# A recurrent layer's output projection with tokens on partitions, finished token tile by token tile

**Trace summary.** How to read it: one execution, slowest core, us unless ns; L and a number is a source line. 1 busy time by engine, 2 the same in 40 slices (tenths; PEclk the granted TensorE clock), 3 DMA queues, 4 the chain that set the end, 5 groups by cost and what they waited for, 6 DMA issues and landing times.

```text
span 2263.2 us, 26695 instructions
## 1 busy us (share of the span) xinstructions
PE 2208.3 (98%) x10574; PEld 1782.7 (79%) x10574; DVE 1205.7 (53%) x1991; ACT 817.8 (36%) x1363; POOL 490.4 (22%) x335
## 2 busy tenths in 40 slices
PE   8999999999999999999999999999998979999999
PEld 7778887787888888877768888888776857877877
DVE  4655457565744443355557444433888675443443
ACT  4334333335323222234443322222487323323322
POOL 2532334240511011123334011021111141100100
PEclk9999999999999999999999999999999999999999
DMA  4222224121233333332222333333232322322322
GB/s 156 84 59 82 80 80 127 60 75 56 86 101 93 101 95 94 102 103 85 85 66 85 101 93 101 95 95 101 91 96 84 94 70 84 89 79 79 93 75 84
DMA packets 87898, 201.45 MB, mean 89 GB/s; under 512 B 7736, under 2 KB 46904, under 8 KB 87776
## 3 DMA queue, kind: packets, MB, share of 16 engines
q1 hardware_dynamic: 83184, 189.62, 27.5%
q10 hardware_dynamic: 4592, 10.13, 1.4%
HBM read 197.54 MB, written 2.18 MB: 88 GB/s over the span
## 4 chain that ended last, share of the span: by engine, by line
PE 89%; DVE 6%; ACT 2%; issue 2%; POOL 1%; DMA 1%; SPq 0%; ACTq 0%; DVEq 0%; POOLq 0%
PE PS L573 52%; PE PS L619 5%; PE PS L621 5%; PE PS L620 5%; PE PS L644 2%; PE PS L645 2%; PE PS L646 2%; PE PS L1113 2%; PE PS L715 1%; PE PS L701 1%; PE PS L691 1%; PE PS L960 1%; PE PS L939 1%; PE PS L949 1%; PE PS L1106 1%
## 5 line engine op out<-in xcount | busy, mean ns | idle before, releaser
L1781 DVE TENSOR_TENSOR WL<-WR,WH 128x1024 fp32r<-128x1024 f32 x353 | 469.5, 1336 | 712.8 <-ACT WH L1161 712.3
L1161 ACT ACTIVATE WH<-WR 128x1024 fp32r<-128x1024 f32 x353 | 370.8, 1056 | 688.1 <-DMA WR<-in_ws 671.5
L573 PE MATMUL PS<-XH,WH 128*128 128x512 f32 x1024 | 403.4, 394 | 19.4 <-ACT XH L1170 12.5
L573 PE MATMUL PS<-XL,WH 128*128 128x512 f32 x1024 | 399.8, 390 | 0.0
L573 PE MATMUL PS<-XH,WL 128*128 128x512 f32 x1024 | 399.7, 390 | 0.0
L573 PEld LDWEIGHTS PS<-XH,WH 128*128 128x128 f32 x1024 | 193.1, 189 | 64.2 <-issue 14.4
L573 PEld LDWEIGHTS PS<-XL,WH 128*128 128x128 f32 x1024 | 193.1, 189 | 41.3 <-issue 1.4
L573 PEld LDWEIGHTS PS<-XH,WL 128*128 128x128 f32 x1024 | 193.0, 188 | 40.3
L619 PE MATMUL PS<-XH,WH 128*128 128x512 f32 x544 | 222.3, 409 | 2.3 <-ACT A_V L1288 1.6
L621 PE MATMUL PS<-XH,WL 128*128 128x512 f32 x544 | 213.7, 393 | 0.0
L620 PE MATMUL PS<-XL,WH 128*128 128x512 f32 x544 | 213.1, 392 | 0.0
(11 more groups left out here) (336 smaller groups left out, 3736.4 us busy)
## 6 DMA issues: line engine op xcount, KB each, us to landing
WR<-in_ws SPq DMA_DIRECT2D x281, 512.0 KB, 3.6
WR<-in_ws SPq DMA_DIRECT2D x144, 256.0 KB, 3.1
B_CB<-gates ACTq DMA_DIRECT2D x8, 512.0 KB, 4.0
A_WB<-weight_rows_out ACTq DMA_DIRECT2D x24, 128.0 KB, 3.1
XTOK<-in_x SPq DMA_DIRECT2D x4, 512.0 KB, 6.3
out<-OUT SPq DMA_DIRECT2D x8, 256.0 KB, 2.0
R_D<-in_decay ACTq DMA_DIRECT2D x4, 256.0 KB, 3.5
GAIN<-in_post ACTq DMA_DIRECT2D x1, 512.0 KB, 4.6
```

The source lines that it names most:

```text
L573: mm = pe.matmul(PS[:, bank + o, :], l, r, start=first and kk == 0 and i == 0, stop=last and kk == 1 and i == 2)
L1161: nc.scalar.activation(WH[:, s, :], WR[:, s, :], ACT.Copy).then_inc(hi_ready, 1)
L1781: tt(WL[:, s, :], WR[:, s, :], WH[:, s, :].bitcast(F32), ALU.subtract).then_inc(lo_ready, 1)
```

**Starting point.**

| what | value |
|---|---|
| time, median of 3 runs | 2265.78 us |
| time of the profiled execution | 2265.0 us |
| its span | 2263.2 us |
| TensorE matmul busy | 2208.3 us, 98% |
| VectorE busy | 1205.7 us, 53% |
| ScalarE busy | 817.8 us, 36% |
| GpSimd busy | 490.4 us, 22% |
| granted TensorE clock, mean | 0.993 |

**Reference program.**

```python
def rms_norm(x, g):
    xf = x.astype(jnp.float32)
    y = xf * lax.rsqrt(jnp.mean(xf * xf, axis=-1, keepdims=True) + RMS_EPS)
    return (y * g.astype(jnp.float32)).astype(x.dtype)

# end of rglru_mixer: 1536 -> 1024 features
    y = hseq.astype(h.dtype) * jax.nn.silu(gate)
    return y @ w_out
# second_block, for each of its two layers
        x = x + rms_norm(o, norm_post[layer])
        h = rms_norm(x, norm_pre[layer])      # of the next layer
# beginning of retention_mixer: 1024 -> 6144 features
    u = h @ w_in
    q, k, v, gate = ...                       # 256, 256, 512, 512 per head
    q = apply_rotary(q, cos, sin)
    k = apply_rotary(k, cos, sin) * (QK_HEAD ** -0.5)
```

**Change tried.**

- The output projection has its tokens on partitions: the stationary operand is a block of 128 tokens of CH or CL, the moving one is a row block of 512 weights. Features 0 to 511 are in banks 4 to 7, one bank for each tile of 128 tokens, features 512 to 1023 in banks 0 to 3.
- Of the second half's six units the last three are gone through by token tile: all three for tile 0, then all for tile 1, and so on. So the three buffers come free during the last tile.
- The sums of squares for the norm come from ScalarE (Square with a sum along the free axis). The sums of matmuls with ones are gone. Root and reciprocal are one column of 128 numbers for each tile; ScalarE scales the tile by it, TensorE turns its 8 blocks of 128 x 128, and VectorE adds each to R with norm_post's gain and splits it.
- Retention's first head begins with its gate, four units gone through by token tile too: three units for tiles 0, 1, 2, the fourth unit for tiles 0, 1, 2, then all four for tile 3. Then come queries and keys, then values. Its turning by position uses two other buffers (R_T0).
- GpSimd squares R by token tile: one product of 128 x 1024, and three additions of halves.

```diff
@@ weight order
+            if U["R"] <= u < U["R"] + 8:
+                return [ws[U["R"] + (u - U["R"] + 4) % 8]]
@@ TensorE
-            group(U["LO"], 6, CH, CL, 4, ready=recurrent)
-            pe.wait_ge(lg_ready, 12)
-            group(U["LO"] + 6, 6, CH, CL, 0, between={3: lambda: post_sums(0, 4)})
-            post_sums(4, 8).then_inc(stat_done, 1)
+            def by_tile(b, units, k0, hi, lo, bank, first, last):
+                for i, u in enumerate(units):
+                    if b == 0:
+                        pe.wait_ge(lo_ready, u + 1)
+                    for kk in range(2):
+                        k = k0 + 2 * i + kk
+                        xh, xl = stationary_x(hi, k, b), stationary_x(lo, k, b)
+                        wh, wl = (w[:, u % RING, kk * T:(kk + 1) * T] for w in (WH, WL))
+                        yield k
+                        ends = last and i == len(units) - 1 and kk == 1
+                        pe.matmul(PS[:, bank + b, :], xh, wh, start=first and i == 0 and kk == 0, stop=False)
+                        pe.matmul(PS[:, bank + b, :], xh, wl, start=False, stop=False)
+                        mm = pe.matmul(PS[:, bank + b, :], xl, wh, start=False, stop=ends)
+                    if b == TB - 1:
+                        mm.then_inc(unit_used, 1)
+                    elif ends and hi is CH:
+                        mm.then_inc(lo_done, 1)
+            def mixed_turned(b):
+                pe.wait_ge(lo_even, 2 * b + 2)
+                for k in range(DT):
+                    mm = pe.transpose(PS[:, b + 4 * (k // 4), (k % 4) * P:(k % 4 + 1) * P],
+                                      L_O[:, b, k * P:(k + 1) * P], ident)
+                mm.then_inc(lo_turned, 1)
+            def gate_tile(b, units, k0, first, last):
+                for k in by_tile(b, units, k0, XH, XL, 0, first, last):
+                    pe.wait_ge(xt_hi, 8 * b + k + 1)
+                    pe.wait_ge(xt_lo, 8 * b + k + 1)
+            group(U["LO"], 6, CH, CL, 4, stationary=False, ready=recurrent)
+            pe.wait_ge(lg_ready, 12)
+            for j in range(3):
+                unit(U["LO"] + 6 + j, j, CH, CL, 0, j == 0, False, False)
+            for b in range(TB):
+                for _ in by_tile(b, [U["LO"] + 9 + i for i in range(3)], 6, CH, CL, 0, False, True):
+                    pass
+                if b:
+                    mixed_turned(b - 1)
+            r0 = U["R"]
+            gate_tile(0, [r0, r0 + 1, r0 + 2], 0, True, False)
+            mixed_turned(3)
+            for b in (1, 2):
+                gate_tile(b, [r0, r0 + 1, r0 + 2], 0, True, False)
+            for b in range(3):
+                gate_tile(b, [r0 + 3], 6, False, True)
+            gate_tile(3, [r0, r0 + 1, r0 + 2, r0 + 3], 0, True, True)
...
-                group(u + 4, 4, XH, XL, other, stationary=False, free=None if h else variance_read(2, 8))
-                pe.wait_ge(rr_step, 4 * h + 4)
+                else:
+                    first_sums()
+                    group(u + 4, 4, XH, XL, other, free=variance_read(2, 7))
+                    pe.wait_ge(rsg_ready, 4)
+                    pe.wait_ge(rg_ready, 4)
@@ ScalarE
+            def mixed_normal(b):
...
+                nc.scalar.activation(L_J[:, :], PS[:, b, :], ACT.Square, accum_out=L_S[:, 1, b:b + 1])\
+                    .then_inc(full_sq, 1)
+                act.wait_ge(lo_step, 2 * b + 2)
+                nc.scalar.activation(L_S[:, 2, b:b + 1], L_S[:, 2, b:b + 1], ACT.Sqrt).then_inc(lo_std, 1)
+                act.wait_ge(lo_rstd, b + 1)
+                for d in range(2):
+                    nc.scalar.activation(L_O[:, b, T * d:T * d + T], PS[:, (b + 4) % 8 if d == 0 else b, :], ACT.Copy,
+                                         scale=L_S[:, 3, b:b + 1]).then_inc(lo_even, 1)
+            def tile_high(b):
+                for k in range(DT):
+                    act.wait_ge(lo_added, 8 * b + k + 1)
+                    c = VEC["pre1"] + k
+                    nc.scalar.activation(XH[:, k, b * P:(b + 1) * P], R[:, k, b * P:(b + 1) * P], ACT.Copy,
+                                         scale=VC[:, c:c + 1]).then_inc(xt_hi, 1)
+            mixed_normal(0)
+            split(U["R"] + 1)
+            mixed_normal(1)
+            tile_high(0)
+            split(U["R"] + 2)
+            mixed_normal(2)
+            tile_high(1)
+            mixed_normal(3)
+            split(U["R"] + 3)
+            tile_high(2)
+            split(U["R"] + 4)
+            tile_high(3)
@@ GpSimd
-            squares(7, R, residual(6), 6, 40)
+            for b in range(TB):
+                cols = slice(b * P, (b + 1) * P)
+                pool.wait_ge(lo_added, 8 * b + 8)
...
+                nc.gpsimd.tensor_tensor(L_SQ[:, :, :], R[:, :, cols], R[:, :, cols], ALU.mult).then_inc(sqt_step, 1)
+                for i, n in enumerate((4, 2)):
+                    pool.wait_ge(sqt_step, 4 * b + i + 1)
+                    nc.gpsimd.tensor_tensor(L_SQ[:, 0:n, :], L_SQ[:, 0:n, :], L_SQ[:, n:2 * n, :], ALU.add)\
+                        .then_inc(sqt_step, 1)
+                pool.wait_ge(sqt_step, 4 * b + 3)
+                nc.gpsimd.tensor_tensor(SQS[:, cols], L_SQ[:, 0, :], L_SQ[:, 1, :], ALU.add).then_inc(sqt_step, 1)
@@ VectorE
+            def mixed_added(b):
+                cols = slice(b * P, (b + 1) * P)
+                dve.wait_ge(lo_turned, b + 1)
...
+                    stt(R[:, k, cols], PS[:, b + 4 * (k // 4), (k % 4) * P:(k % 4 + 1) * P], VC[:, c:c + 1],
+                        R[:, k, cols], ALU.mult, ALU.add).then_inc(lo_added, 1)
+            mixed_rstd(0)
+            split(U["R"] + 1)
+            mixed_rstd(1)
+            mixed_added(0)
+            tile_low(0)
+            split(U["R"] + 2)
+            mixed_rstd(2)
+            mixed_added(1)
+            tile_low(1)
+            mixed_rstd(3)
+            split(U["R"] + 3)
+            mixed_added(2)
+            tile_low(2)
+            split(U["R"] + 4)
+            mixed_added(3)
+            tile_low(3)
+            split(U["R"] + 6)
+            variance(6, 6, T + 4)
+            rstd(6, T + 4)
```

More of the change, by code:

```diff
@@ L187, in program @@
         L_SG = a("L_SG", [P, 4, T])
-        L_O = sb("L_O", [P, DT, T], at=rec_at)
-        L_SQ = sb("L_SQ", [P, DT, T], at=rec_at + 4 * DT * T)
+        L_O = sb("L_O", [P, TB, D], at=rec_at)
+        L_SQ = sb("L_SQ", [P, DT, P], at=arena + (-arena) % 512 + 100 * 1024)
+        L_J = sb("L_J", [P, T], at=arena + (-arena) % 512 + 104 * 1024)
         a = Arena()
@@ L206, in program @@
         R_T = [sb("R_T1", [P, 2, T], at=base_qk + 16384), sb("R_T2", [P, 2, T], at=base_qk + 16384 + 4096)]
+        R_T0 = [sb("R_T3", [P, 2, T], at=base_qk - 24576), sb("R_T4", [P, 2, T], at=base_qk - 20480)]
         PS = ctx.enter_context(nc.psum_tensor("PS", [P, 8, 512], F32))
@@ L216, in program @@
         unit_used = sem("unit_used")
-        consts_in, vec_in, rota_in, rotr_in, gain_in, decay_in, sel_in = (
-            sem("consts_in"), sem("vec_in"), sem("rota_in"), sem("rotr_in"), sem("gain_in"), sem("decay_in"),
-            sem("sel_in"))
+        consts_in, vec_in, rota_in, rotr_in, gain_in, decay_in = (
+            sem("consts_in"), sem("vec_in"), sem("rota_in"), sem("rotr_in"), sem("gain_in"), sem("decay_in"))
         x_part = [sem(f"x_part{i}") for i in range(4)]
@@ L230, in program @@
         t_done, pt_copied, pv_done, o_copied = sem("t_done"), sem("pt_copied"), sem("pv_done"), sem("o_copied")
-        st_turned, st_copied, st_step, st_exp, st_z = (
-            sem("st_turned"), sem("st_copied"), sem("st_step"), sem("st_exp"), sem("st_z"))
-        bc_done, bc_used, y_sum = sem("bc_done"), sem("bc_used"), sem("y_sum")
+        y_sum = sem("y_sum")
         g_ready, u_ready, sg_ready, gs_ready, ht_ready, hh_ready, hl_ready = (
@@ L236, in program @@
             sem("hl_ready"))
-        fz_done, lf_step, lf_exp, nc_ready, cb_done, cb_ready, dg_ready = (
-            sem("fz_done"), sem("lf_step"), sem("lf_exp"), sem("nc_ready"), sem("cb_done"), sem("cb_ready"),
+        fz_done, lf_step, lf_exp, nc_ready, dg_ready = (
+            sem("fz_done"), sem("lf_step"), sem("lf_exp"), sem("nc_ready"),
             sem("dg_ready"))
@@ L247, in program @@
             sem("bt_done"), sem("h_done"), sem("y_done"))
-        lo_copied, post_mul = sem("lo_copied"), sem("post_mul")
+        lo_done, lo_step, lo_std, lo_rstd, lo_even, lo_turned, lo_added = (
+            sem("lo_done"), sem("lo_step"), sem("lo_std"), sem("lo_rstd"), sem("lo_even"), sem("lo_turned"),
+            sem("lo_added"))
+        half_sq, full_sq, xt_hi, xt_lo, sqt_step = (
+            sem("half_sq"), sem("full_sq"), sem("xt_hi"), sem("xt_lo"), sem("sqt_step"))
         rt_turned, rt_ready = sem("rt_turned"), sem("rt_ready")
@@ L452, in program @@
         e_done, st_hi, sel_ready = sem("e_done"), sem("st_hi"), sem("sel_ready")
-        gv_ready, post_sq, fold_step = sem("gv_ready"), sem("post_sq"), sem("fold_step")
```

(119 more changed lines are left out.)

**Forecast.** The prediction took TensorE, 98% busy, as the bound: 23.8 us removed - 3.5 for transposes - 7 for waits = 13 us less, about 2252 us, range 2245 to 2259.

**After the run.** The edit hardly moved the run time (-0.3%).

| what | before | after |
|---|---|---|
| time, median of 7 runs each, us | 2265.78 (2264.15 to 2266.63) | 2259.26 (2257.31 to 2260.15) |
| ratio, 95% interval | | 0.997 [0.996, 0.9981] |
| span of the profiled execution, us | 2263.2 | 2258.1 |

The kernel is 6.5 us faster, about half of what was forecast, and the time lies just above the range.

A forecast was written before the change was run, and what follows sets the result against it.

The forecast's parts named there:

- What was removed: Between output projection and next projection: norm's tail, 20.4 us, and sums inside the projection, 3.43 us, leave TensorE: 23.8 us.
- The transposes: In the norm: 32 added TensorE transposes cost 3.5 us, by 1.75 us for 16.
- The waits: At the norm: TensorE waits where the per-tile chain does not hide, estimated 5 to 9 us, 7 used in the sum.
- GpSimd beside VectorE: In the per-tile chain: VectorE doubles its time while GpSimd squares, 744 against 1524 ns.
- the scenario named as the way to a slower kernel: Per-tile chains run serially on VectorE, 10 us against TensorE's 5; 20 us of waits return: about 2268 us; slower 0.04.
- The forecast's own figure: In the per-tile chain: ScalarE and VectorE need about 5 us each per tile, weight splits included.
- Where TensorE would wait most: At the third gate unit: not loadable before the last tile begins, its split behind that tile's normalisation on both engines.
- The first head's new order: In the first head: turning hides under the values, about 22 us, which is enough.

**Why the prediction was half right.**

**The main cause.** The change takes the norm's serial tail off TensorE's path, and gives more than half of the gain back in two new waits and the lower clock behind them: of 23.8 us removed, 3.5 went into transposes, 9.0 into the waits and 4.4 into work at the lower rate, which leaves 6.9 us; 6.5 were measured. The waits come from VectorE, on two counts that were tried apart. With GpSimd's squares cut to an eighth, the kernel took 2252.0 us instead of 2259.3; with the third gate unit split before the last tile's normalisation, 2253.6; with both, 2245.9, where TensorE waits 1.5 us in this stretch and its clock stays at 1.00.

**What was removed: right.** The forecast said that the norm's sums by matmul, its full-width root and reciprocal and the block-by-block chain cost TensorE 23.8 us. The sum above closes with that number to within 0.4 us. With both causes taken away the kernel came to 2245.9 us, 19.8 less than before, where 23.8 - 3.5 less the 1.5 us of waits left give 18.8; in the traces the stretch from the last 72 matmuls of the projection to the end of the statistics is 18.0 us shorter. This term was not undone alone; it is read from the traces.

**The transposes: right.** 3.5 us were forecast for 32, and at the full rate they cost 4 x 0.88 = 3.5 us.

**The waits: the step that failed.** The forecast put "5 to 9 us" on what the per-tile chain would not hide, and used 7; it cost 13.4. The waits themselves were 9.0 us, at the upper end; what was left out, at no cost and without a reason, is that TensorE came out of the waits of 3.65 and 5.39 us at the 1.2 GHz level and did its next 3 and 6 us of work at half the rate. That is 4.4 us more, and enough to put the time above the range. The profile of the kernel before showed it already: in 1828 to 1840 us, around the norm's idle time, the granted clock was 0.63. The page "TensorE: Matmul & The Clock Gate" of the Trainium skill, section "What's actually happening", gives two levels, 1.2 and 2.4 GHz; the trace agrees, with 0.50 in 1837.8 to 1843.9 us and 1.00 behind it.

**GpSimd beside VectorE: right in kind, too small.** The forecast took a doubling from the kernel before (744 against 1524 ns for a product on VectorE). Measured was 5.76 against 2.18 us for the eight lows of a tile, 2.6 times, as one short instruction lasted 1986 ns beside a GpSimd product of 1940. With that, VectorE began the additions of the four tiles at 1816.1, 1825.8, 1837.7 and 1846.6 us: 9 to 12 us a tile. That is the pace of the scenario named as the way to a slower kernel, "some 10 us a tile". It cost 13.4 us and not the 20 named there: the gate's matmuls on tile 3 begin at 1855.3 us, and its last low was done at 1850.9, so the last tile brought no wait. The forecast's own figure, an estimate of some 5 us a tile for VectorE, was too small even without GpSimd: with GpSimd's squares cut and the third gate unit's split moved ahead, VectorE's additions of the tiles follow each other by 5.8 to 6.5 us.

**Where TensorE would wait most: right.** The forecast named the third gate unit, whose split stands behind the last tile's normalisation; it was the longer wait, 5.4 us. It gave as one reason that the unit can't be loaded before the last tile begins. That was not the limit: ScalarE took the unit right after the scaling, without a wait for the DMA, and moving the split ahead of the last tile's normalisation brought the wait to 0.8 us.

**The first head's new order: right.** That turning by position hides under the values was forecast; the first head takes 67.45 us from the end of its statistics to its transposes, 67.46 before.

**What to carry to other kernels.**

When a serial tail is cut into tiles that hide under matmuls, add up each engine's time per tile with the neighbours it will run beside: a VectorE chain of short instructions on SBUF can lose a whole GpSimd instruction when one gets in between, as three of the four tiles did here. GpSimd work that is not urgent is better started behind such a run of short instructions; GpSimd's squares started behind the lows of their tile were worth 6.2 us here. In an in-order queue, put the weight split whose data is already there ahead of the step that waits for another engine (5.7 us here), and price a TensorE wait of several microseconds with the slow matmuls that follow it.

**What the runs showed of the hardware that was not expected.**

- With GpSimd's squares started behind the lows, a VectorE addition of one column (128 x 1) took 1.21 us instead of 0.15 beside a GpSimd addition; in the changed kernel a 128 x 128 low took 1986 ns instead of 341. The loss goes by the length of the GpSimd instruction, not by that of the one held. Additions with one operand in PSUM were not held (2.15 us for eight beside a product, 2.14 to 2.15 without, for tiles 1 to 3). The page "SBUF — State Buffer" of the Trainium skill, section "Who interferes with whom", says that a VectorE instruction with at most one SBUF input does not contend with GpSimd, outside the modes that use two ports; the trace agrees, with these 2.15 us.
- Which engine is held can change from tile to tile. For tiles 0 to 2 it was VectorE; for tile 3, with the product 0.15 us behind the first low as against 0.16, the lows ran through in 2.18 us and GpSimd's product took 3.78 us instead of 1.94. It came out the same way, tile by tile, with the third unit's split moved ahead (5.76, 5.73 and 5.77 us, then 2.17). No run here shows what decides it.
- After a wait of 3.65 us TensorE's clock was at 0.51 for 3 us of work, after 5.39 us at 0.50 for 6 us; after waits of 0.3 to 0.7 us in the kernel with both edits it stayed at 1.00. The length of the wait alone does not set it: behind a wait of the same 3.65 us in the kernel with only the split moved ahead, the lower rate lasted for 6.0 us.
